# Two transformer blocks on one core: half of a weight chunk is split later, behind the feed-forward's first residual additions

### Which function is being tuned?

```python
# first block, end of the feed-forward: D_FF = 2816, so 22 tiles of 128, two per chunk of w_down
x = x + g_f[:, None, :] * conv_ffn(h, w_up[l], conv_w[l], conv_b[l], w_down[l])
first = rmsnorm(x, norm_final_g)
...
# second block, layer 0
hn = rmsnorm_2(h, attn_norm[0])
q, k, v = jnp.split(hn @ w_in, 3, axis=-1)
```

### What was edited?

Behind `("down", 9)` nothing is refilled any more. In `last_down`, for the first block's feed-forward alone, the same refill (with the mark that only half 0 is to be made) stands behind `take(0)` and `rest(0)`, the first pair's addition, gain and squares. `other_half` stays where it is.

```diff
@@ down(i)
         if i < 10:
             emit("down_tokens", n, "down", i, 11, DOWN_PARTS)
             st["done"] = n
-            if i == 9:
-
-                st["halves"] = NUMBER[("qkv0", QKV_ORDER[2])]
-            refill(n)
+            if i < 9:
+                refill(n)
@@ last_down(kind, i, pairs, take, rest)
         emit("delta_turned", kind, 0)
         take(0)
         rest(0)
+        if kind == "down":
+            st["halves"] = NUMBER[("qkv0", QKV_ORDER[2])]
+            refill(NUMBER[("down", 9)])
         emit("down_tokens", n, kind, i, pairs, LAST_BY_OUTPUTS[6:8])
         st["done"] = n
         emit("delta", n, kind, 1, 0)
```

### Where does the old version spend its time?

How to read it: one execution, slowest core, us unless ns; L and a number is a source line. 1 busy time by engine, 2 the same in 40 slices (tenths; PEclk the granted TensorE clock), 3 DMA queues, 4 the chain that set the end, 5 groups by cost and what they waited for, 6 DMA issues and landing times.

```text
span 999.7 us, 16660 instructions
## 1 busy us (share of the span) xinstructions
PE 990.8 (99%) x6652; PEld 892.3 (89%) x6652; DVE 719.3 (72%) x1225; ACT 596.9 (60%) x1010; POOL 0.4 (0%) x5
## 2 busy tenths in 40 slices
PE   9999999999999999999999999999999999999997
PEld 8899999998888888899999888888999899888886
DVE  5898888878888888887658665655776558565652
ACT  4778666557566657767647445554665547455452
POOL 0000000000000000000000000000000000000000
PEclk9999999999999999999999999999999999999999
DMA  9975668535656564563326655556554337555521
GB/s 367 396 248 178 267 231 297 202 138 211 210 197 231 222 238 168 209 211 127 127 85 218 207 207 200 180 179 206 213 189 142 127 106 253 193 186 174 207 83 43
DMA packets 28444, 196.73 MB, mean 197 GB/s; under 512 B 3152, under 2 KB 3664, under 8 KB 5584
## 3 DMA queue, kind: packets, MB, share of 16 engines
q1 hardware_dynamic: 28224, 195.41, 55.1%
q10 hardware_dynamic: 144, 0.26, 0.1%
HBM read 194.61 MB, written 1.05 MB: 196 GB/s over the span
## 4 chain that ended last, share of the span: by engine, by line
PE 79%; DVE 13%; ACT 6%; issue 2%; POOLq 0%; DVEq 0%; ACTq 0%
PE PS L1383 16%; PE PS L1270 10%; PE PS L1070 8%; PE PS L1071 7%; PE PS L1072 7%; DVE wlo L1949 7%; PE PS L1274 5%; PE PS L1223 3%; PE PS L1226 3%; PE PS L1224 3%; ACT whi L1545 2%; ACT PB L1833 2%; PE PS L1304 2%; PE PS L1305 2%; PE PS L1306 2%
## 5 line engine op out<-in xcount | busy, mean ns | idle before, releaser
L1949 DVE TENSOR_TENSOR wlo<-raw,whi 128x1024 fp32r<-128x1024 f32 x306 | 358.4, 1217 | 60.4 <-ACT whi L1545 57.8
L1545 ACT ACTIVATE whi<-raw 128x1024 fp32r<-128x1024 f32 x300 | 297.8, 1046 | 58.7 <-PE PS L1383 53.2
L1270 PE MATMUL PS<-HX,whi 128*128 128x512 f32 x736 | 231.1, 395 | 0.0
L1274 PEld LDWEIGHTS PS<-HX,wlo 128*128 128x128 f32 x736 | 138.3, 188 | 32.3
L1070 PE MATMUL PS<-HX,whi 128*128 128x256 f32 x496 | 145.2, 293 | 0.6 <-DVE HX L1923 0.6
L1274 PE MATMUL PS<-HX,wlo 128*128 128x256 f32 x736 | 144.7, 278 | 0.0
L1071 PE MATMUL PS<-HX,whi 128*128 128x256 f32 x496 | 140.3, 283 | 0.0
L1072 PE MATMUL PS<-HX,wlo 128*128 128x256 f32 x496 | 140.2, 283 | 0.0
L1270 PEld LDWEIGHTS PS<-HX,whi 128*128 128x128 f32 x736 | 114.5, 189 | 2.6
L1070 PEld LDWEIGHTS PS<-HX,whi 128*128 128x128 f32 x496 | 94.9, 191 | 5.9 <-issue 4.3
L1071 PEld LDWEIGHTS PS<-HX,whi 128*128 128x128 f32 x496 | 95.0, 192 | 0.2
(11 more groups left out here) (276 smaller groups left out, 1820.5 us busy)
## 6 DMA issues: line engine op xcount, KB each, us to landing
raw<-wall SPq DMA_DIRECT2D x151, 1024.0 KB, 5.1
raw<-wada SPq DMA_DIRECT2D x18, 1024.0 KB, 5.1
raw<-wall SPq DMA_DIRECT2D x8, 512.0 KB, 16.2
GA<-wada SPq DMA_DIRECT2D x2, 1024.0 KB, 20.2
GA<-alibi SPq DMA_DIRECT2D x1, 2048.0 KB, 9.7
raw<-wall SPq DMA_DIRECT2D x2, 768.0 KB, 5.8
X<-xt SPq DMA_DIRECT2D x1, 1024.0 KB, 5.0
KM<-wada SPq DMA_DIRECT2D x1, 1024.0 KB, 14.2
```

The costliest lines, as they stand in the source:

```text
L1270: e.matmul(PS[:, b + nt, :], whi[place(n)][:, at + nt * 128:at + nt * 128 + 128], HX[:, k, :, :].rearrange("p h t -> p (h t)"), start=k == ...
L1274: m = e.matmul(PS[:, b + nt, 0:T], wlo[place(n)][:, at + nt * 128:at + nt * 128 + 128], Hh[:, k, :], start=False, stop=k == 7, skip_group_ ...
L1545: e.activation(whi[place(n)][:, c], raw[i % RAW][:, c], ACT.Copy).then_inc(*up("a_whi", (n, half)))
L1949: e.tensor_tensor(wlo[place(n)][:, c], raw[i % RAW][:, c], f32(whi[place(n)][:, c]), ALU.subtract).then_inc(*up("v_wlo", (n, half)))
```

### What were the times without the change?

| | |
|---|---|
| median of 3 runs | 1001.15 us |
| the profiled execution | 1001.78 us, span 999.7 us |
| TensorE (PE) busy | 990.8 us, 99% of the span |
| VectorE (DVE) busy | 719.3 us, 72% |
| ScalarE (ACT) busy | 596.9 us, 60% |
| granted TensorE clock, mean | 1.0 |
| `wlo` halves on VectorE, L1949 | 306, 1217 ns mean |
| `whi` halves on ScalarE, L1545 | 300, 1046 ns mean |
| first and last residual addition of L2335 | 199.3 and 412.4 us (the last eight of its 14 belong to the feed-forward) |

### What was expected?

TensorE was taken to bound the kernel, busy 990.8 of 999.7 us. With 1.1 us won and about 1.0 us of ScalarE plus 1.2 us of VectorE in series, net 1.1 us late, 1001.15 became 1002.2 us, range 1000.8 to 1003.2.

### What happened to the run time?

Change in run time: +0.12%.

The changed kernel takes 1002.44 us (median of 20 runs, 1002.01 to 1003.38) against 1001.31 us for the kernel before in the same comparison (1000.82 to 1002.12, 20 runs). The ratio is 1.0012, 95% interval [1.0006, 1.0017]: 1.1 us slower, which is more than its uncertainty and less than 0.2%.

A forecast was written before the change was run, and what follows sets the result against it.

The forecast's parts named there:

- The first addition: First residual addition on VectorE: starts about 1.1 us sooner, at about 401.1 instead of 402.18, closing TensorE's 0.69 us gap.
- the forecast's way to 1003.4 us: Partial sums and transposes release the first addition, nothing won; serial 1.04 + 1.23 = 2.3 us; slower by over 0.2%: chance 0.10.
- The second addition: Second pair of additions: starts near 405.2 instead of 404.03, behind ScalarE's 1.04 us and then VectorE's 1.2 us.
- The second group of transposes: Transposes in the middle of the next projection: about 0.5 us later, as ScalarE copies the last partial sum later.
- The third addition and then the sum of squares: Third pair moves from 409.38 to about 410.5; VectorE/ScalarE chain reaches the sum of squares late by the full 1.1 us.
- The faster way, to 1000.3 us: Later additions find slack, so TensorE keeps its early start and the kernel ends near 1000.3 us; no separate chance given.

### Why the prediction held

The main cause: the half chunk's rounding on ScalarE (1.04 us), which had run hidden under VectorE's backlog, now stands between the first and the second pair of residual additions, and VectorE waits 0.98 us for it. VectorE's own subtraction (about 1.15 us) was only moved within the same chain, and costs behind the first pair what it saves ahead of it. With the rounding alone put back in its old place and the subtraction left behind the first pair, VectorE's wait vanished, the stretch from the first transpose of the partial sums to the sum of squares fell from 19.06 to 18.00 us (17.99 us before the change), and the kernel took 1001.59 us, just as the kernel before beside it. The change itself took 1002.44 against 1001.31 us in a comparison of its own. These stretches come from one profiled execution of each kernel.

Step by step:

- The first addition was to start 1.1 us sooner, as VectorE has one half less ahead of it. Measured from the first transpose it starts 1.14 us sooner (1.23 instead of 2.37 us), and TensorE's gap of 0.69 us at the projection's start closed. The partial sums and their transposes did not hold it back, so the forecast's way to 1003.4 us, on which they would have held it back, did not happen.
- The second addition was to come about 1.2 us late, behind ScalarE's 1.04 us and then VectorE's 1.2 us. It comes 1.07 us late, and VectorE's row shows the order: a wait of 0.98 us for ScalarE, 1.23 us of subtraction, the addition. The Trainium skill, in "PSUM — Partial Sum Buffer", section "Engine vs sequencer instructions", says that the queues of ScalarE and VectorE are strictly first in, first out. The trace agrees: in the 0.98 us VectorE did nothing, though the transposes for the second pair had ended at 400.27 us, 2 us before that wait began, and ScalarE's partial-sum copy stood behind the second pair's tiles for the 1.21 us in which ScalarE waited for the addition; with the two steps swapped the copy ran in that wait.
- The second group of transposes was to end 0.5 us late. TensorE resumed the projection 7.99 us behind the first transpose instead of 7.49 us, so 0.5 us late and not 1.07 us, because before the change the last partial sum had been copied 0.58 us ahead of need. On the way it stalls for 1.41 us, much the longest of the new gaps, yet that stall is not the cause: with the last partial sum copied ahead of the second pair's tiles it vanished, 0.45 us came back (ScalarE's work behind the second pair was shorter by about that), and the gap at the fifth tile grew from 0.60 to 1.45 us. With half 0 made behind the second pair it vanished too, and nothing was won over the kernel before: the stretch was 17.99 us in both.
- The third addition and then the sum of squares were to be late by the full 1.1 us, with no slack behind them. Both are 1.07 us late, and the remaining 581.9 us are the same in both kernels to 0.1 us. So 1.07 us of the chain show in the difference of the medians, 1.13 us. The faster way, to 1000.3 us if the later additions found slack, did not happen: they found none.

The forecast of 1002.2 us lies 0.2 us under the median. It was built on the median of 1001.15 us of three runs; the twenty runs beside the changed kernel gave 1001.31 us, which is most of that difference.

What the runs leave open: whether a place exists in which the head's 1.14 us can be kept. Moving both parts of half 0 behind the second pair as well only gave the time of before (1001.75 against 1001.59 us, ratio 1.0000 [0.9991, 1.0009]): the head's win was spent on a subtraction ahead of the third pair, 1.13 us more than before; a place behind the sum of squares was not tried.

### What carries over to other kernels?

Where two engines hand a chain back and forth, a piece of work that both must do (one after the other) cost least in these runs where the first engine's part ran under work of the second: under the backlog as before, or under another subtraction. Moved into the chain, its second part only changed place but its first part became a wait; so ask of each part by itself what it runs under. And where the waiting engine shows a long new stall, follow the chain to the last point at which the engine that bounds the kernel waits for it: of a stall that is removed ahead of that point only what the chain itself became shorter is won (0.45 of 1.41 us here), and most of the rest shows again further on (0.85 us more at the fifth tile).

### What did the runs show of the hardware?

The stretch ahead of the change differed by up to 0.76 us between profiled executions (the first transpose at 399.81, 399.24, 399.26, 399.76 and 399.05 us), two thirds of the effect that was looked for. It arises for the most part in the first 10 us, where TensorE multiplies ones to warm up: these 56 small matmuls took 9.04, 8.44, 8.19, 8.98 and 8.31 us in the same five executions. From their end to the first transpose there are 389.75 to 389.81 us in four of the five; in the one with the early rounding there are 390.08 us, and the runs do not show why. Before, and then after the change:

```profile
0.99 9.04 PE L1114 MATMUL PS<-ONES 128*128 128x128 f32 x56 [0.99 <-POOL ONES L1046]
```

```profile
0.99 8.44 PE L1115 MATMUL PS<-ONES 128*128 128x128 f32 x56 [0.99 <-POOL ONES L1047]
```

By stretches (start:end, length, then TensorE's busy time with its matmuls in brackets; the granted clock stands behind POOL), two before and one after:

```profile
5.00:6.00 1.00, 1.00 (x6) 1.00 (x6) 0.00 (x0) 0.11 (x1) 0.00 (x0) 1.00 1.00 410
6.00:7.00 1.00, 1.00 (x10) 1.00 (x9) 0.76 (x2) 0.76 (x2) 0.00 (x0) 1.00 0.99 418
```

```profile
5.00:6.00 1.00, 1.00 (x10) 1.00 (x10) 0.00 (x0) 0.05 (x1) 0.00 (x0) 1.00 1.00 410
```

The matmuls come faster from some moment on: their starts lie 213 ns apart and then 112 ns. The row's granted clock shows 1.00 throughout, so here it is the spacing of the matmuls that tells. The first matmul of the fast spacing starts at 6.2 us before and at 4.9 us after the change; in the other three executions at 4.3, 6.0 and 4.5 us. With six more matmuls at the slow spacing, each 0.10 us longer, the warm-up before took 0.60 us more than the one after. The Trainium skill, in "TensorE: Matmul & The Clock Gate", section "What you observe", states that this transition varies by 500 ns either way from run to run. The five executions here spread wider: 1.8 us lie between the earliest and the latest. An effect of 1 us in 1000 is therefore read from an event behind this stretch, and not from the span.
